# Twenty attention heads as one pipeline, with the gate projections set between their steps and the branch projections behind the last head

## The chip, the cores and the metric

The kernel runs on one core of a Trainium2 chip. Its compute engines each work through a queue of their own: TensorE (PE in the profile, its weight loads PEld) multiplies matrices, VectorE (DVE) and ScalarE (ACT) work on elements, GpSimd (POOL) clears buffers, and SyncE (SP) starts the weight transfers. An engine takes its instructions strictly in the order in which the program gives them, and waits on semaphores. The metric is the time of one execution on the device in microseconds (us); lower is better.

## The reference

The program is two transformer layers (an mLSTM layer and an HGRN2 layer with a mixture of experts) followed by a third block, for 256 tokens of width 1024 in float32. The change concerns the third block alone:

```
h = rms_norm(x, g_mix);  proj = h @ w_in
q_m, k_m, v_m, q_f, k_f, v_f, f_logit, q_c, a_m, a_f, a_c = split(proj)
y_m = moba_attention(...)      # 8 heads of 64; with 256 tokens it is plain causal attention
y_f = fox_attention(...)       # 8 heads of 64, causal, with a forget bias on the scores
y_c = memory_attention(...)    # 4 heads of 128 over 256 memory rows, not causal
merged = (sigmoid(a_m) * (y_m @ w_br_moba)
          + sigmoid(a_f) * (y_f @ w_br_fox)
          + sigmoid(a_c) * (y_c @ w_br_mem))
x = x + merged @ w_out
```

`a_m`, `a_f` and `a_c` are three projections of `h`, each 1024 x 1024 (the gate projections). Each `y` has width 512, so a branch projection is 512 x 1024.

## The kernel before

**Weights.** All large products keep float32 accuracy by splitting both operands in a high and a low part. Weights come in units of 1 MB (128 partitions x 2048 elements; a 1024 x 512 piece is two units) through three buffers `raw`. ScalarE rounds a unit to its high part (`hi`, L516, into `whi`), VectorE subtracts that from the unit (`lo`, L1252, into `wlo`), and TensorE runs three products for each 128 x 128 block (`three`, L813 to L815). `whi` and `wlo` hold three units; the split runs two units ahead of TensorE (`LEAD = 2`), so the `hi` of unit u + 2 waits until TensorE has used unit u - 1.

**The third block.** Each engine has its own straight list of instructions; the order written there is the order in which they run. After the query, key and value projections (7 x 2 units) come three attention stages, one for each branch, called MOBA, FOX and MEM here (8, 8 and 4 heads), and then 18 units: for each branch four units of its gate projection and two of its branch projection.

**One head.** TensorE computes the scores (L1172; FOX adds its bias in L1174, the causal mask is added in L1176). VectorE takes the row maxima (L1975 to L1977), ScalarE the exponentials with their sums (L780). VectorE divides by the sums (L1954 to L1956), TensorE transposes the probabilities (L1186), VectorE copies them out of PSUM (L1966), and TensorE multiplies the values with them (L1198, L1200). When all heads of a 128-row tile of `y` are done, VectorE splits it into a high and a low part (L1986, L1987). In a step, TensorE issues the scores of head s, the transposes of head s - 1 and the values of head s - 2; VectorE issues the division of head s - 1, the copy of head s - 2 and the maxima of head s. The pipeline is drained at the end of each branch.

**PSUM.** It has eight banks of 128 x 512, taken as four pairs that go round. A head's scores and transposes use one pair, an output tile another one; TensorE waits for the fourth last pair to be free (`ps_free`).

**Gates.** VectorE copies a gate projection out of PSUM (L1997), ScalarE turns it into a sigmoid (L787), and VectorE multiplies the branch projection with it (L2008) and adds it to the sum (L2010). The sum is transposed (L1211) and multiplied with `w_out`.

Of the kernel before, what the change touches and what calls it, by code (L numbers as in the profile page):

```python
# [23 lines left out]
SEQ, D = 256, 1024  # L24
# [43 lines left out]
PAIR_FFN2 = PAIR_ATT + 12 + 12 + 8 + 12 + 2 + 2 + 2  # L68
# [15 lines left out]
def t_bank_s(gh):  # L84

    b = 0 if gh < A_HEADS else 1 if gh < 2 * A_HEADS else 2
    i = gh - BRANCHES[b][0]
    before = max(0, i - 2) if b == 2 else max(0, (i - 1) // 2)
    return 2 * ((PAIR_ATT + 12 * b + i + before) % 4)
# [32 lines left out]
def build(nc, t, out):  # L122
# [4 lines left out]
    with ctx:  # L127
# [95 lines left out]
        b_raw, b_sig = sem("b_raw"), sem("b_sig")  # L223
# [42 lines left out]
        sg = tok(Z[:, 0:2048])  # L266
# [76 lines left out]
        def _(sp):  # L343
# [96 lines left out]
            for b in range(3):  # L440
                m_matrix(w, w_in2, A_COL + D * b, 2)
                m_matrix(w, w_br[b], 0, 2, 4)
# [27 lines left out]
        def _(act):  # L470
# [65 lines left out]
            def second_half(scale=None, shift=None, split=True):  # L536
# [5 lines left out]
                for k in range(4):  # L542
                    src = ps[:, bank + k // 2, SEQ * (k % 2):SEQ * (k % 2) + SEQ]
                    if scale is None:
                        ins = act.activation(AF[:, 4 + k, :], src, ACT.Copy)
# [226 lines left out]
            for gh0, heads, dh, causal, fox in BRANCHES:  # L772
                for i in range(heads):
                    gh = gh0 + i
# [9 lines left out]
            for b in range(3):  # L784
# [16 lines left out]
        def _(pe):  # L801
# [354 lines left out]
            for b, (gh0, heads, dh, causal, fox) in enumerate(BRANCHES):  # L1156
# [3 lines left out]
                s_bank = {}  # L1160
                o_bank = {}
                n0 = 128 if causal else 256
                for step in range(heads + 2):
                    if step < heads:
                        h = step
                        s_bank[h] = bank = pair(w)
                        assert bank == t_bank_s(gh0 + h)
                        ro, kt = dh * (h % per), h // per
                        q, k = qT[ro:ro + dh, kt, :], kT[ro:ro + dh, kt, :]
                        for i, (c0, n) in enumerate(((0, n0), (n0, 256))):  # L1170
                            o = ps[:, bank, c0:c0 + n]
                            ins = pe.matmul(o, q[:, 128 * i:128 * (i + 1)], k[:, 0:n], start=True, stop=not causal)  # L1172
                            if fox:
                                pe.matmul(o, fox_l[:, h, 128 * i:128 * (i + 1)], fox_r[:, 0:n], start=False, stop=False)  # L1174
                            if causal:
                                ins = pe.matmul(ps[:, bank, c0 + n - 128:c0 + n], identb[:, :], maskb[:, 0, :],  # L1176
                                                start=False, stop=True)
                        ins.then_inc(t_s, 1)
                    if 1 <= step <= heads:
                        h = step - 1  # L1180
                        bank = s_bank[h] + 1
                        pe.wait_ge(t_p, gh0 + h + 1)
                        p = prb[:, (gh0 + h) % 2, :]
                        cuts = ((0, 0), (128, 128), (256, 256)) if causal else ((0, 0), (256, 128), (128, 256), (384, 384))
                        for c_in, c_out in cuts:
                            ins = pe.transpose(ps[:, bank, c_out:c_out + 128], p[:, c_in:c_in + 128], ident)  # L1186
                        ins.then_inc(t_tp, 1)
                    if step >= 2:
                        h = step - 2
                        ro, kt = dh * (h % per), h // per  # L1190
                        if kt not in o_bank:
                            o_bank[kt] = pair(w)
                        bank = o_bank[kt]
                        pe.wait_ge(t_pt, gh0 + h + 1)
                        p = pts[:, (gh0 + h) % 2, :]
                        v = mkv[:, 1] if b == 2 else qkv[:, 3 * b + 2]
                        q0 = 128 if causal else 0
                        pe.matmul(ps[ro:ro + dh, bank, 0:256], v[:, 0, dh * h:dh * (h + 1)], p[:, 0:256],  # L1198
                                  start=True, stop=False)
                        pe.matmul(ps[ro:ro + dh, bank, q0:256], v[:, 1, dh * h:dh * (h + 1)], p[:, 256:512 - q0],  # L1200
                                  start=False, stop=True).then_inc(t_o, 1)
            pe.wait_ge(t_y, 12)
            for b in range(3):
                m_matrix(w, 2)
                m_matrix(w, 2, 4, HH, HL, 4 * b)
# [19 lines left out]
        def _(dve):  # L1225
# [766 lines left out]
            for b in range(3):  # L1992
# [8 lines left out]
                for c in range(2):  # L2001
                    if c == 1:
                        los(w, 1)
# [47 lines left out]
```

## Time and profile before

| | us |
|---|---|
| median of 3 runs | 1781.2 (1779.49 to 1790.2) |
| profiled execution, span from first to last instruction | 1781.3 |
| attention of the third block, from its first score to the first gate product | 89.3 (1348.24 to 1437.54) |
| the 18 gate and branch units | 98.1 (1437.54 to 1535.60) |

The profiled execution has no time of its own beside its span, and the span lies 0.1 us from the median of the runs, so sums made on the span are taken as they are. A row of the timeline gives start and length of an instruction (or of several alike), and in brackets how long its engine sat idle before it and what it waited for. Matmuls overlap, so their rate is read from start to start.

### The profile page before, as it was taken

To read this page: it belongs to the slowest core of one execution; us is meant where nothing else is said; L and a number is where in the kernel's file an instruction comes from. 1 tells how busy PE (TensorE), PEld (TensorE's weight loads), DVE (VectorE), ACT (ScalarE), POOL (GpSimd) and SP (SyncE) were. 2 spreads that over 40 slices of the span, in tenths; PEclk is the share of its full clock that TensorE was granted. 3 is DMA by queue.
4 is the path that set the end of the run, shared out by engine and by line. 5 is a ranking of instruction groups with operands and counts; after the bars stand their busy time and mean duration, and the time that the engine had idled before them with its cause. 6 is when DMAs were issued, how large, how long until landed. Compare 5 with 4: busy or idle time off the path is not lost.

```text
span 1781.3 us, 20714 instructions
## 1 busy us (share of the span) xinstructions
PE 1539.1 (86%) x8072; PEld 1300.5 (73%) x8072; DVE 1249.3 (70%) x1271; ACT 772.1 (43%) x765; POOL 9.6 (1%) x11
## 2 busy tenths in 40 slices
PE   1887779898898776699999999987997899879998
PEld 0874569797797675588778887776774578769896
DVE  5964778687555885388888888888795556544554
ACT  1232323333245423277777777774342233333332
POOL 0000000000000000000000000000000000000000
PEclk9996579999788888699999999998995899889999
DMA  8671549788344304189899898883251036435652
GB/s 305 226 254 50 183 158 307 259 299 303 118 135 139 106 1 160 29 278 320 300 310 323 300 324 297 311 289 104 100 186 36 1 102 206 144 116 160 210 169 98
DMA packets 195490, 343.55 MB, mean 193 GB/s; under 512 B 10496, under 2 KB 88928, under 8 KB 189280
## 3 DMA queue, kind: packets, MB, share of 16 engines
q1 hardware_dynamic: 189280, 339.76, 56.4%
q10 hardware_dynamic: 6144, 2.87, 0.6%
q8 instruction: 46, 0.75, 0.2%
q14 instruction: 20, 0.16, 0.0%
HBM read 341.56 MB, written 1.05 MB: 192 GB/s over the span
## 4 chain that ended last, share of the span: by engine, by line
PE 42%; DVE 10%; issue 4%; ACT 2%; DVEq 0%; ACTq 0%
PE ps L813 12%; PE ps L815 12%; PE ps L814 12%; DVE wlo L1252 2%; PE ps L923 1%; PE ps L971 1%; PE ps L1172 1%; ACT whi L516 1%; DVE acc L1769 1%; PE ps L1198 0%; ACT Z L780 0%; DVE Z L1903 0%; DVE Z L1901 0%; DVE col L1898 0%; DVE acc L1926 0%
## 5 line engine op out<-in xcount | busy, mean ns | idle before, releaser
L1252 DVE TENSOR_TENSOR wlo<-raw,whi 128x2048 fp32r<-128x2048 f32 (+2 forms) x220 | 480.4, 2193 | 227.9 <-ACT whi L516 222.0
L516 ACT ACTIVATE whi<-raw 128x2048 fp32r<-128x2048 f32 (+2 forms) x220 | 402.7, 1835 | 444.4 <-PE ps L815 306.7
L813 PE MATMUL ps<-whi,AH 128*128 128x512 f32 (+1 forms) x848 | 336.4, 397 | 44.2 <-DVE wlo L1252 24.3
L814 PE MATMUL ps<-wlo,AH 128*128 128x512 f32 (+1 forms) x848 | 330.2, 389 | 0.0
L815 PE MATMUL ps<-whi,AL 128*128 128x512 f32 (+1 forms) x848 | 329.6, 389 | 0.0
L813 PE MATMUL ps<-AH,whi 128*128 128x256 f32 x896 | 259.6, 290 | 17.3 <-DVE AL L1335 9.3
L814 PE MATMUL ps<-AL,whi 128*128 128x256 f32 x896 | 258.3, 288 | 0.0
L815 PE MATMUL ps<-AH,wlo 128*128 128x256 f32 x896 | 258.2, 288 | 0.0
L813 PEld LDWEIGHTS ps<-whi,AH 128*128 128x128 f32 x848 | 163.8, 193 | 84.4 <-issue 41.5
L813 PEld LDWEIGHTS ps<-AH,whi 128*128 128x128 f32 x896 | 177.2, 198 | 19.7 <-issue 17.3
L815 PEld LDWEIGHTS ps<-whi,AL 128*128 128x128 f32 x848 | 163.4, 193 | 30.3
L814 PEld LDWEIGHTS ps<-wlo,AH 128*128 128x128 f32 x848 | 163.8, 193 | 28.8 <-issue 0.5
L814 PEld LDWEIGHTS ps<-AL,whi 128*128 128x128 f32 x896 | 177.2, 198 | 0.1
L815 PEld LDWEIGHTS ps<-AH,wlo 128*128 128x128 f32 x896 | 176.9, 197 | 0.0
L813 PE MATMUL ps<-whi,HH 128*128 128x512 f32 x400 | 159.6, 399 | 9.5 <-DVE wlo L1252 9.5
L815 PE MATMUL ps<-whi,HL 128*128 128x512 f32 x400 | 157.1, 393 | 0.0
L814 PE MATMUL ps<-wlo,HH 128*128 128x512 f32 x400 | 157.1, 393 | 0.0
L1275 DVE SCALAR_TENSOR_TENSOR acc<-raw,cond,acc 128x2048 f32<-128x2048 f32 x48 | 112.8, 2349 | 14.9 <-DMA raw<-in_ada_w 12.8
L1252 DVE TENSOR_TENSOR wlo<-acc,whi 128x2048 fp32r<-128x2048 f32 (+1 forms) x48 | 101.5, 2115 | 27.2 <-ACT whi L516 24.5
L516 ACT ACTIVATE whi<-acc 128x2048 fp32r<-128x2048 f32 (+1 forms) x48 | 85.3, 1777 | 55.8 <-PE ps L815 55.0
L813 PEld LDWEIGHTS ps<-whi,HH 128*128 128x128 f32 x400 | 76.0, 190 | 26.4 <-issue 9.8
L815 PEld LDWEIGHTS ps<-whi,HL 128*128 128x128 f32 x400 | 75.9, 190 | 16.3
(307 smaller groups left out, 1618.6 us busy)
## 6 DMA issues: line engine op xcount, KB each, us to landing
raw<-in_ada_w SPq DMA_DIRECT2D x48, 1024.0 KB, 5.2
raw<-in_w_in SPq DMA_DIRECT2D x26, 1024.0 KB, 5.1
raw<-in_moe_w_up SPq DMA_DIRECT2D x24, 1024.0 KB, 7.2
raw<-in_h_w_in SPq DMA_DIRECT2D x16, 1024.0 KB, 5.3
raw<-in_moe_w_gate SPq DMA_DIRECT2D x16, 1024.0 KB, 6.8
raw<-in_moe_w_down SPq DMA_DIRECT2D x16, 1024.0 KB, 5.5
acc<-in_moe_w_down SPq DMA_DIRECT2D x16, 1024.0 KB, 7.1
raw<-in_m_w_in SPq DMA_DIRECT2D x12, 1024.0 KB, 5.6
```

Source lines behind the costliest of these rows:

```text
L516: act.activation(whi[:, h, 0:n], raw_at[s][:, 0:n], ACT.Copy).then_inc(w_hi, 1)
L813: pe.matmul(o, sh, mh, start=first, stop=False)
L814: pe.matmul(o, sh, ml, start=False, stop=False)
L815: return pe.matmul(o, sl, mh, start=False, stop=last)
L923: ins = pe.matmul(ps[:, bank + k // 2, SEQ * (k % 2):SEQ * (k % 2) + 128 * tiles], TS[:, i, 512 * q + 128 * k:512 * q + 128 * (k + 1)], ch ...
L971: ins = pe.matmul(ps[:, bank + i, :], place[:, j, 128 * i:128 * (i + 1)], e_out[:, j, 512 * c:512 * c + 512], start=j == 0, stop=j == tile ...
L1172: ins = pe.matmul(o, q[:, 128 * i:128 * (i + 1)], k[:, 0:n], start=True, stop=not causal)
L1252: dve.tensor_tensor(wlo[:, h, 0:n], raw_at[s][:, 0:n], whi[:, h, 0:n].bitcast(fp), ALU.subtract)\
L1275: dve.scalar_tensor_tensor(acc[:, chunk, :], raw_at[s], cond[:, k:k + 1], acc[:, chunk, :], ALU.mult, ALU.add).then_inc(ada_used, 1)
L1769: dve.tensor_tensor(e_hid[:, c % 2, 0:tiles, 0:n], e_hid[:, c % 2, 0:tiles, 0:n], ps[:, bank:bank + tiles, 0:n], ALU.mult).then_inc(e_prod, 1)
```

## The change

- The three attention stages become one pipeline of 22 slots over 20 heads, with no drain between branches. Slot s issues on TensorE the scores of head s, half a gate unit (12 of its 24 products), the transposes of head s - 1 and the values of head s - 2. Slots 0 and 1 hold two halves each, the other 20 slots one half each: 12 gate units in all.
- A unit's `hi` and `lo` are issued in the slot that holds its first half: on ScalarE behind that slot's exponentials, on VectorE behind its maxima. These are slots 0 and 1 and every even slot from 2 to 20.
- Scores and transposes use two pairs of banks in turn (0 to 3), outputs banks 4 and 5, all gate projections banks 6 and 7. The scores of head s wait until the copy of head s - 2 is done (`t_pt`).
- The sigmoid becomes half of tanh(a/2) + 1: ScalarE takes the tanh straight from PSUM, VectorE's merge is one instruction (tanh + 1, times the branch projection), and the factor 0.5 goes into the copy of the transposed sum.
- The six branch units follow the last head, on three pairs of banks.

```diff
+PAIR_FFN2 = PAIR_ATT + 12 + 2 + 2 + 2
...
+ATT_UNITS = (gate_units(0) + gate_units(1) + gate_units(2)
+             + branch_units(0) + branch_units(1) + branch_units(2))
+ATT_HALVES = (2, 2) + (1,) * 20
+ATT_SLOTS = len(ATT_HALVES)
+ATT_INSIDE = sum(ATT_HALVES) // 2
...
+def att_bank(u):
+
+    return 6 if u < ATT_INSIDE else (0, 2, 6)[(u - ATT_INSIDE) % 3]
...
+    return 2 * (gh % 2)
+
+
+def t_bank_o(n):
+
+    return 4 + n % 2
...
+            first_unit = w.unit - LEAD
+            for slot in range(ATT_SLOTS + 1):
+                if slot < N_HEADS:
...
-            for b in range(3):
-                his(w, 4)
-                act.wait_ge(b_raw, b + 1)
-                act.activation(sg, sg, ACT.Sigmoid).then_inc(b_sig, 1)
-                his(w, 2)
-            second_half()
+                for u, i in att_halves(slot) if slot < ATT_SLOTS else [(u, 0) for u in range(ATT_INSIDE, len(ATT_UNITS))]:
+                    if i == 0:
+                        hi(w)
+                    kind, b, c, k0 = ATT_UNITS[u]
+                    if i == 1 and kind == "g" and k0 == 4:
+                        act.wait_ge(w_used, first_unit + u + 1)
+                        act.activation(gate_at[b][c], ps[:, att_bank(u):att_bank(u) + 2, :], ACT.Tanh, scale=0.5)\
+                           .then_inc(g_tanh, 1)
+                        act.wait_ge(g_tanh, 2 * b + c + 1)
+                        act.sem_inc(ps_free, 1)
+            second_half(factor=0.5)
...
+            def scores(gh):
+
+                b, h = HEAD_OF[gh]
+                _, _, dh, causal, fox = BRANCHES[b]
                 per = 128 // dh
...
+                at_least(pe, t_pt, gh - 1)
+                bank = t_bank_s(gh)
...
+            for slot in range(ATT_SLOTS):
+                halves = att_halves(slot)
+                if slot < N_HEADS:
+                    scores(slot)
+                stream_half(*halves[0])
+                if 1 <= slot <= N_HEADS:
+                    prob_transposes(slot - 1)
+                for half_ in halves[1:]:
+                    stream_half(*half_)
+                if slot >= 2:
+                    head_values(slot - 2)
+            for u in range(ATT_INSIDE, len(ATT_UNITS)):
+                for i in range(TT):
+                    stream_half(u, i)
...
+            def merge(u):
+
+                _, b, c, _ = ATT_UNITS[u]
+                dve.wait_ge(g_tanh, 2 * b + c + 1)
+                dve.wait_ge(w_used, first_unit + u + 1)
+                bank = att_bank(u)
+                cut = slice(512 * c, 512 * c + 512)
+                dst = TS[:, :, cut] if b == 0 else tok(flatA[:, 0:1024])
+                free(w, dve.scalar_tensor_tensor(dst, gate_at[b][c], 1.0, ps[:, bank:bank + 2, :], ALU.add, ALU.mult))
+                if b:
+                    link(dve.tensor_tensor(TS[:, :, cut], TS[:, :, cut], dst, ALU.add))
+
+            def stream(u, i):
+
+                kind, _, _, k0 = ATT_UNITS[u]
+                if i == 0:
+                    lo(w)
+                elif kind == "b":
+                    merge(u)
+                elif k0 == 4:
+                    w.next_pair()
+
+            for slot in range(ATT_SLOTS):
+                if 1 <= slot <= N_HEADS:
+                    normalise_probs(slot - 1)
+                if slot >= 2:
+                    copy_probs(slot - 2)
+                if slot < N_HEADS:
+                    score_max(slot)
+                if slot - 3 in OUT_LAST:
+                    split_values(slot - 3)
+                for u, i in att_halves(slot):
+                    stream(u, i)
+            split_values(N_HEADS - 1)
```

Three places show what stands in a row before and now. An engine's rows give the line, the instruction, out<-in, and in brackets the semaphores that it waits for.

VectorE before, one step in the middle of the MOBA heads: division, copy, maxima, and the next step follows at once.

```order
L1954 RECIPROCAL col<-col 128x2 [waits t_exp]
L1955 TENSOR_SCALAR Z<-Z,col 128x128 [waits vec_step]
L1956 TENSOR_SCALAR Z<-Z,col 128x256
L1966 COPY GB<-ps 128x384 [waits t_o,t_tp]
L1975 TENSOR_REDUCE col<-ps 128x1 [waits t_pt,t_exp,t_s]
L1976 TENSOR_REDUCE col<-ps 128x1
L1977 TENSOR_SCALAR col<-col 128x2 [waits vec_step]
L1986 CAST HH<-ps 128x256 [waits t_o]
```

VectorE now, from the maxima of an even slot to the copy of the next one.

```order
L2060 TENSOR_REDUCE col<-ps 128x1 [waits t_exp,t_s]
L2061 TENSOR_REDUCE col<-ps 128x1
L2062 TENSOR_SCALAR col<-col 128x2 [waits vec_step]
L2071 CAST HH<-ps 128x256 [waits t_o]
L2072 TENSOR_TENSOR HL<-ps,HH 128x256 [waits vec_step]
L1340 TENSOR_TENSOR wlo<-raw,whi 128x2048 [waits w_hi]
L2040 RECIPROCAL col<-col 128x2 [waits t_exp]
L2041 TENSOR_SCALAR Z<-Z,col 128x128 [waits vec_step]
L2042 TENSOR_SCALAR Z<-Z,col 128x256
L2050 COPY GB<-ps 128x384 [waits t_o,t_tp]
```

The `lo` of a weight unit (L1340, L1252 before) has moved between the maxima of one slot and the division and copy of the next.

ScalarE before, at the end of the attention: the last head's exponentials, then the splits of four units, then the table load and the first sigmoid.

```order
L780 ACTIVATE Z,col<-ps,col 128x256 [waits t_tp,t_max]
L780 ACTIVATE Z,col<-ps,col 128x256
L516 ACTIVATE whi<-raw 128x2048 [waits w_used,raw_full2]
L516 ACTIVATE whi<-raw 128x2048 [waits w_used,raw_full0]
L516 ACTIVATE whi<-raw 128x2048 [waits w_used,raw_full1]
L516 ACTIVATE whi<-raw 128x2048 [waits w_used,raw_full2]
L787 ACT_TABLE_LOAD
L787 ACTIVATE Z<-Z 128x2048 [waits b_raw]
```

ScalarE now, in two slots in the middle of the MOBA heads and the start of a third.

```order
L823 ACTIVATE Z,col<-ps,col 128x128 [waits t_tp,t_max]
L823 ACTIVATE Z,col<-ps,col 128x256
L557 ACTIVATE whi<-raw 128x2048 [waits w_used,raw_full2]
L823 ACTIVATE Z,col<-ps,col 128x128 [waits t_tp,t_max]
L823 ACTIVATE Z,col<-ps,col 128x256
L833 ACTIVATE Z<-ps 128x1024 [waits w_used]
L823 ACTIVATE Z,col<-ps,col 128x128 [waits g_tanh,t_tp,t_max]
```

The `hi` of a unit (L557, L516 before) stands behind the exponentials of its slot, and the tanh (L833) behind those of every fourth slot, with no table load between.

TensorE before, in the middle of the MOBA heads: transposes and values of earlier heads, then the next scores, which wait for a pair of banks.

```order
L1186 MATMUL ps<-cst,Z 128x128 [waits t_p]
L1186 MATMUL ps<-cst,Z 128x128 x2
L1198 MATMUL ps<-GB,Z 64x256 [waits t_pt,ps_free]
L1200 MATMUL ps<-GB,Z 64x128
L1172 MATMUL ps<-acc 128x128 [waits ps_free]
L1176 MATMUL ps<-maskb,identb 128x128
L1172 MATMUL ps<-acc 128x256
```

TensorE now, at the same place; behind the scores follow the twelve products of a half gate unit, of which the first is shown.

```order
L1236 MATMUL ps<-cst,Z 128x128 [waits t_p]
L1236 MATMUL ps<-cst,Z 128x128 x2
L1251 MATMUL ps<-GB,Z 64x256 [waits t_pt]
L1253 MATMUL ps<-GB,Z 64x128
L1220 MATMUL ps<-acc 128x128 [waits t_pt]
L1224 MATMUL ps<-maskb,identb 128x128
L1220 MATMUL ps<-acc 128x256
L861 MATMUL ps<-whi,AH 128x512
```

The scores (L1220) now wait for the copy of the head two before them, and the gate products (L861 to L863) stand behind the scores.

## Rows read from the trace of the kernel before

**Rows 1.** The page: the span of the profiled execution.

```profile
span 1781.3 us, 20714 instructions
```

**Rows 2.** Busy time by stage: MOBA, FOX, MEM, the 18 units; PEclk is granted clock.

```profile
1348.24:1384.74 36.50, 35.62 (x104) 19.15 (x104) 18.14 (x62) 7.30 (x32) 0.00 (x0) 0.50 0.00 1
1384.74:1416.96 32.22, 27.98 (x138) 16.91 (x137) 18.98 (x64) 7.30 (x32) 0.00 (x0) 0.97 0.00 1
1416.96:1437.54 20.58, 14.23 (x49) 9.87 (x48) 13.47 (x38) 5.88 (x17) 0.00 (x0) 0.80 0.00 1
1437.54:1535.60 98.06, 98.06 (x432) 81.03 (x432) 56.65 (x32) 39.28 (x21) 0.00 (x0) 1.00 0.55 178
```

**Rows 3.** Timeline of ScalarE and VectorE: one weight unit's split, and what follows.

```profile
1495.42 1.90 ACT L516 ACTIVATE whi<-raw 128x2048 fp32r<-128x2048 f32 x1
1497.34 2.29 DVE L1252 TENSOR_TENSOR wlo<-raw,whi 128x2048 fp32r<-128x2048 f32 x1 [3.84 <-ACT whi L516]
1499.55 1.22 DVE L2008 TENSOR_TENSOR AF<-ps,Z 128x1024 f32<-128x1024 f32 x1
```

**Rows 4.** Timeline of TensorE: one step of a MOBA head, at the lower clock.

```profile
1358.54 0.79 PE L1172 MATMUL ps<-acc 64*128 64x128 f32 x2
...
1360.72 0.85 PE L1186 MATMUL ps<-cst,Z 128*128 128x128 f32 x3
...
1362.97 0.79 PE L1172 MATMUL ps<-acc 64*128 64x128 f32 x2
```

**Rows 5.** Timeline of TensorE: one step of a FOX head, at the full clock.

```profile
1393.47 0.48 PE L1172 MATMUL ps<-acc 64*128 64x128 f32 x2
...
1395.58 0.50 PE L1186 MATMUL ps<-cst,Z 128*128 128x128 f32 x3
...
1396.80 0.49 PE L1172 MATMUL ps<-acc 64*128 64x128 f32 x2
```

**Rows 6.** Timeline of TensorE: values, scores, transposes, values of MEM heads.

```profile
1425.41 0.60 PE L1198 MATMUL ps<-GB,Z 128*128 128x256 f32 x2
...
1426.28 1.03 PE L1172 MATMUL ps<-acc 128*128 128x256 f32 x4
1428.24 0.66 PE L1186 MATMUL ps<-cst,Z 128*128 128x128 f32 x4 [0.93 <-DVE Z L1956]
1428.93 0.67 PE L1198 MATMUL ps<-GB,Z 128*128 128x256 f32 x2
```

**Rows 7.** Timeline of VectorE and ScalarE: the softmax of FOX heads.

```profile
1394.55 0.17 DVE L1954 RECIPROCAL col<-col 128x2 f32<-128x2 f32 x1 [0.98 <-ACT Z L780]
...
1395.22 0.55 DVE L1966 COPY GB<-ps 128x384 f32<-128x384 f32 x1
1395.98 0.29 DVE L1975 TENSOR_REDUCE col<-ps 128x1 f32<-128x128 f32 x1 [0.21 <-DVE GB L1966]
...
1396.84 0.37 ACT L780 ACTIVATE Z<-ps,col 128x128 f32<-128x128 f32 x1 [2.32 <-DVE col L1977]
...
1397.79 0.17 DVE L1954 RECIPROCAL col<-col 128x2 f32<-128x2 f32 x1 [0.98 <-ACT Z L780]
```

**Rows 8.** Timeline: from the last branch product to the transposes of the sum.

```profile
1535.37 0.39 PE L815 MATMUL ps<-whi,HL 128*128 128x512 f32 x1
1536.92 1.22 DVE L2008 TENSOR_TENSOR AF<-ps,Z 128x1024 f32<-128x1024 f32 x1
...
1539.51 3.68 PE L1211 MATMUL ps<-cst,TS 128*128 128x128 f32 x16 [3.75 <-DVEq L2012]
```

**Rows 9.** Timeline of TensorE, HGRN2 layer: blocks of 32 products with idle time between.

```profile
618.30 3.84 PE L1075 MATMUL ps<-Z 128*128 128x128 f32 x32
625.60 5.46 PE L1075 MATMUL ps<-AF 128*128 128x128 f32 x32 [3.46 <-DVE AF L1667]
...
640.14 3.84 PE L1075 MATMUL ps<-Z 128*128 128x128 f32 x32 [1.80 <-DVE Z L1667]
```

**Rows 10.** Busy time of a stretch that follows 3.46 us without TensorE work.

```profile
1271.71:1279.00 7.29, 6.84 (x20) 5.45 (x21) 7.00 (x5) 1.06 (x1) 0.00 (x0) 0.53 0.53 180
```

More of the change, by code:

```diff
@@ L67, with gate_units, branch_units, att_halves @@
 PAIR_ATT = PAIR_MOE + E_PAIRS * N_EXPERTS + 2 + 2 + 2 + 7 + 1 + 6
-PAIR_FFN2 = PAIR_ATT + 12 + 12 + 8 + 12 + 2 + 2 + 2
+PAIR_FFN2 = PAIR_ATT + 12 + 2 + 2 + 2
+HEAD_OF = tuple((b, h) for b, (_, n, _, _, _) in enumerate(BRANCHES) for h in range(n))
+N_HEADS = len(HEAD_OF)
+OUT_OF = tuple(4 * b + (h * BRANCHES[b][2]) // 128 for b, h in HEAD_OF)
+OUT_LAST = {max(g for g in range(N_HEADS) if OUT_OF[g] == n): n for n in range(12)}
+def gate_units(b):
+    return tuple(("g", b, c, k0) for c in range(2) for k0 in (0, 4))
+def branch_units(b):
+    return tuple(("b", b, c, 0) for c in range(2))
+ATT_UNITS = (gate_units(0) + gate_units(1) + gate_units(2)
[3 more added lines that the diff above has]
+ATT_INSIDE = sum(ATT_HALVES) // 2
+assert ATT_SLOTS == N_HEADS + 2 and len(ATT_UNITS) == ATT_INSIDE + 6
+def att_halves(slot):
+    done = sum(ATT_HALVES[:slot])
+    return [divmod(x, 2) for x in range(done, done + ATT_HALVES[slot])]
+def att_bank(u):
+    return 6 if u < ATT_INSIDE else (0, 2, 6)[(u - ATT_INSIDE) % 3]
 FEATURE_TPS = (4, 6, 8, 10, 12, 14, 16, 24, 26)
@@ L534, in _, with second_half @@
             halves_set = [0]
-            def second_half(scale=None, shift=None, split=True):
+            def second_half(scale=None, shift=None, split=True, factor=1.0):
                 n = halves_set[0]
@@ L771, in _ @@
                     root(2 * (512 // NORMED[n][2]))
-            for gh0, heads, dh, causal, fox in BRANCHES:
-                for i in range(heads):
-                    gh = gh0 + i
+            first_unit = w.unit - LEAD
+            for slot in range(ATT_SLOTS + 1):
+                if slot < N_HEADS:
+                    gh = slot
+                    _, _, dh, causal, _ = BRANCHES[HEAD_OF[gh][0]]
                     act.wait_ge(t_max, gh + 1)
@@ new lines, in scores, with prob_transposes @@
+                ins.then_inc(t_s, 1)
+            def prob_transposes(gh):
+                causal = BRANCHES[HEAD_OF[gh][0]][3]
+                bank = t_bank_s(gh) + 1
+                pe.wait_ge(t_p, gh + 1)
+                p = prb[:, gh % 2, :]
+                cuts = ((0, 0), (128, 128), (256, 256)) if causal else ((0, 0), (256, 128), (128, 256), (384, 384))
+                for c_in, c_out in cuts:
+                    ins = pe.transpose(ps[:, bank, c_out:c_out + 128], p[:, c_in:c_in + 128], ident)
+                ins.then_inc(t_tp, 1)
@@ new lines, in _, with stream_half @@
+            unit_at = {}
+            def stream_half(u, i):
+                kind, b, c, k0 = ATT_UNITS[u]
+                if i == 0:
+                    if kind == "b":
+                        pe.wait_ge(t_y, 4 * b + 4)
+                    if k0 == 0:
+                        p, _ = w.next_pair()
+                        pe.wait_ge(ps_free, p if u < ATT_INSIDE else p - 2)
+                    n, unit_at[u] = w.next_unit()
+                    pe.wait_ge(w_lo, n + 1)
+                wh = whi[:, unit_at[u], :].rearrange("p (k n) -> p k n", k=4)
+                wl = wlo[:, unit_at[u], :].rearrange("p (k n) -> p k n", k=4)
+                sh, sl, s0, kts = (AH, AL, k0, KT) if kind == "g" else (HH, HL, 4 * b, 4)
+                for k in range(4):
+                    ins = three(ps[:, att_bank(u) + i, :], sh[:, s0 + k, 128 * i:128 * (i + 1)],
+                                sl[:, s0 + k, 128 * i:128 * (i + 1)], wh[:, k, :], wl[:, k, :],
+                                k0 + k == 0, k0 + k == kts - 1)
+                if i == 1:
+                    ins.then_inc(w_used, 1)
@@ L1991, in _ @@
[L1991 to L2010 removed]
+            first_unit = w.unit - LEAD
@@ L2011, in _ @@
+            split_values(N_HEADS - 1)
+            for u in range(ATT_INSIDE, len(ATT_UNITS)):
+                stream(u, 0)
+                stream(u, 1)
             counts["ts"] += 1
             dve.sem_inc(ts_ready, 1)
-            to_features(w)
+            to_features(w, factor=0.5)
             first_unit = w.unit - LEAD
```

186 lines of the change are left out of this document (68 added, 118 removed).

## The prediction

> **What bounds the kernel now.** I went from the span [rows 1] to busy time by stage [rows 2], and from there into the timelines of the third block, because the change touches nothing else. Its two parts differ. In the 18 gate and branch units TensorE is busy for 98.06 of 98.06 us at the full clock: it is the bound there, and the vector and scalar work (56.65 and 39.28 us) lies beside it. In the 89.3 us of attention TensorE is the bound only for the MOBA heads (35.62 busy of 36.50 us), and there the granted clock is 0.50, its lower level of 1.2 GHz, so the heads take twice their time. FOX runs at 0.97 with 4.2 us idle; MEM at 0.80 with 6.4 us idle, mostly waiting for the chain maxima, exponentials, division, copy. What can be gained here is therefore about 18 us of low clock in MOBA and some 14 us of idle time, low clock and drains in the other two.
>
> **What the new order costs TensorE.** All prices at the full clock. Half a gate unit is 98.06 / 18 / 2 = 2.72 us [rows 2]. A MOBA head: scores (1360.72 - 1358.54) / 2 = 1.09, transposes and values (1362.97 - 1360.72) / 2 = 1.13, halved because these rows stand at half the clock [rows 4]. A FOX head: scores 2.11, transposes and values 1.22 [rows 5]. A MEM head: scores 1.03, transposes 0.69, values 0.87 [rows 6]. A slot in which TensorE never waits thus takes 4.94 us (MOBA), 6.05 (FOX), 5.31 (MEM).
>
> **The wait that it adds.** In an even slot VectorE stands at `lo`, which waits for `hi`, which stands on ScalarE behind the slot's exponentials. Queued behind `lo` on VectorE are the division of this head and the copy of the head before it; and the next slot's scores wait for that copy, with the gate products queued behind the scores on TensorE. So the scores of one slot and those of the next are joined by one chain: maxima 0.86, exponentials 0.95, division 0.67, copy 0.55 [rows 7], and between exponentials and division now `hi` 1.92 and `lo` 2.21 [rows 3]. That is 7.16 us behind the end of the scores, and 0.2 for hand-overs (0.21 lies between the end of a copy and the next maxima in [rows 7]). From scores to scores an even slot takes 1.09 + 7.36 = 8.45 us (MOBA), 9.47 (FOX), and in MEM 8.7, with 0.3 estimated for its wider tiles (512 columns against 384). TensorE has 4.94, 6.05 and 5.31 us of work there: it waits 3.4 to 3.5 us. In an odd slot there is no `lo`, the chain is scores + 3.2 us, and TensorE is the bound.
>
> Sum of the stage. Slots 0 and 1: the second head's scores begin after 1.09 + 4 x 1.36 = 6.5 us, its chain takes 8.45, together 15.0. Slots 2 to 7: 3 x (8.45 + 4.94) = 40.2. Slots 8 to 15: 4 x (9.47 + 6.05) = 62.1. Slots 16 to 19: 2 x (8.7 + 5.31) = 28.0. Slots 20 and 21 hold no scores: 2 x 2.72 + 0.69 + 2 x 0.87 = 7.9. In all 153.2 us. Before, the attention and the same 12 gate units took 89.3 + 12 x 5.45 = 154.7. The pipeline gains 1.5 us: the nine waits (30.9 us) eat what the interleaving brings.
>
> **The clock.** Two prices, both bounded only. At its start the stage runs at the lower clock, as MOBA does now. Dense products bring the clock back; the stretch of [rows 10] needed 7.29 us at 0.53 for that, which loses 7.29 x 0.47 = 3.4 us, and a block in [rows 9] loses 5.46 - 3.84 = 1.6. I take 2.5 us. Then the nine waits. After 3.46 us idle the block of products in [rows 9] needs 5.46 instead of 3.84 us; after 1.80 us idle it needs 3.84. Another idle time of 3.46 us was followed by [rows 10], 3.4 us lost. The new waits are of just that length, and what follows each is an odd slot, in which TensorE is the bound, so nothing hides a low clock. A wait thus costs from 0 (as after 1.80 us) to 3.4 us, and I take 2.1, nearer to [rows 9], where work and idle time alternate as they will here: 9 x 2.1 = 18.9 us, with ends 0 and 30.6.
>
> **Parts with one answer.** The six branch units follow the heads as six of the 18 units do now: 32.7 us before and after. VectorE has for each `lo` 2.21, merge 1.22, addition 1.23: 4.7 of 5.45 us. The one-instruction merge is not in this trace; it lies between one pass of 1.22 [rows 3] and two, 2.45, where VectorE would need 5.9 us and cost 6 x 0.4 = 2.6 us; it reads the same bytes as the multiply now, so I take 1.22. At the end, the last merge now waits for a `lo`: products end at 1535.60, the merge starts at 1536.92 [rows 8]. In the new order that `lo` is done by then, which gains 1.3 us. The sigmoids (3 x 1.92), their table load and the six gate copies vanish from beside a TensorE that is busy without a gap: nothing. The tanh, half the columns of a `hi` and so about 1.0 us, must end before the next gate unit writes banks 6 and 7; transposes, values and the next scores (2.2 us or more) cover it; without that cover six of them would cost 6 us. The weight transfers keep up with a unit in 5.45 us now, at a DMA share of 0.55 [rows 2]; a unit in 10 us or more is easier. The factor 0.5 replaces a copy by a multiply of the same shape, taken at nothing; the most would be another pass, 1.2 us [rows 3].
>
> Sum: 1781.3 - 1.5 + 2.5 - 1.3 + 18.9 = 1799.9, say **1800 us**, 1.05% above the 1781.3 of the span, which is the median to 0.1 us.
>
> **The rivals.** (a) *The clock holds.* The waits are there, but two dense halves frame each of them, and the clock doesn't fall, as it doesn't after 1.80 us in [rows 9]. Then 1781.3 - 1.5 + 2.5 - 1.3 = 1781: no change. For it: the FOX heads keep 0.97 with 13% idle. Against: after two idle times of 3.46 us it fell. This is also the case that ends on the other side of my forecast: the price of a wait decides, and below 2.0 us each the result lies within 1%.
>
> (b) *The waits don't form.* If the split's 4.13 us did not stand in the chain, it would be scores + 3.2 us, shorter than every slot, and TensorE would run through: 24 x 2.72 + 8 x 2.22 + 8 x 3.33 + 4 x 2.59 = 120.1 us instead of 154.7, which with start and end gives 1781.3 - 34.6 + 2.5 - 1.3 = 1748. For it: on VectorE the work of an even slot (3.0 + 2.2 us) fits in TensorE's time, so busy time alone shows no bound. Against: `lo` is ahead of the division in VectorE's order, and an engine doesn't pass a waiting instruction. It decides from the point where exponentials, `hi` and `lo` end before TensorE has finished its slot, 3.4 us earlier than I find. The Trainium skill speaks for this rival: its page "Perfetto Trace Analysis", section "Optimization Strategy", says that where the busiest engine changes over time, interleaving such regimes may improve a kernel. The rows agree that there are two regimes; the rule says nothing of where the split lands in the order.
>
> (c) *The clock stays low.* If it fell at each wait and never rose between them, as in MOBA, where 35.62 us busy did not raise it, every slot would be TensorE's at twice its time: 2 x 120 = 240 us against 153, some 1850 us with a rest for the waits. For it: [rows 2], MOBA. Against: dense products as those of the gate halves bring it back within 7 us in [rows 10]. In part (two odd slots low after each wait) it gives 1815 to 1850.
>
> **How the numbers follow.** Forecast, waits and falling clock, 1791 to 1812: 0.52. (a) with the small terms, 1777 to 1791: 0.28. (b): 0.12. (c): 0.08. The range takes the forecast and (a), 1777 to 1812, and leaves out 0.20; its upper end is the sum with 30.6 us for the nine waits. Over 1% slower means above 1799.1 and over 1% faster below 1763.4; 1% is about what a measurement of this kernel can tell from no change. A little over half of the forecast's interval lies above 1799.1: 0.28, with (c) 0.36 slower. (b) is faster: 0.12. The rest, 0.52, is within 1%.
>
> **What would show it.** In the profile of the changed kernel: nine idle times of 3 to 4 us on TensorE before scores, of every second slot, released by VectorE's copy; `lo` starting at the end of a `hi` that starts at the end of the exponentials; the stage from first score to first branch product at some 175 us, or 155 if the clock holds; granted clock in it near 0.85; odd slots longer than 5 to 6 us right behind a wait; no gap before the last merge. I would be wrong if the idle times were absent (then (b)), if they were there and the clock full (then (a)), or if TensorE waited at the gate products, for the tanh or for `wlo`, which I count as covered.

## The result

| | before | after |
|---|---|---|
| median of 4 runs each | 1780.35 us | 1798.65 us (1793.64 to 1804.28) |
| ratio | 1 | 1.012, 95% interval 1.0089 to 1.0151 |
| span of the profiled execution | 1781.3 us | 1802.4 us |

The changed kernel is slower by about 1.2%. The profiled execution after is the slowest of its four runs, so single parts below are compared profile against profile. The time came where the forecast put it, in the third block between its first score and its first branch product. The busy time by stage of the kernel after has these two rows, for the pipeline and for the six branch units behind it (columns as in [rows 2]: length, then busy time and instructions of PE, PEld, DVE, ACT and POOL, then granted clock, DMA share, GB/s).

```profile
1349.20:1524.38 175.18, 146.13 (x577) 105.17 (x577) 76.57 (x174) 46.02 (x98) 0.00 (x0) 0.85 0.22 72
1524.38:1557.30 32.92, 32.92 (x146) 27.01 (x144) 24.39 (x16) 12.05 (x7) 0.00 (x0) 1.00 0.48 162
```

The pipeline takes 175.2 us. Before, the attention and the same 12 gate units took 154.7. TensorE is busy in 146.13 of the 175.18 us, so 29.05 us are idle, and no other engine is close to being full: what limits the stage is a chain, not an engine. The chain of waits, for TensorE from 1340 to 1560 us, names it (time in all, times, longest).

```profile
PE ps L1220 <- DVE GB L2050: 29.1, 10, 3.6
PE ps L1188 <- DVE Z L1991: 7.7, 1, 7.7
PE ps L1220 <- DVEq L2016: 1.5, 1, 1.5
```

All the idle time of the stage is one kind of wait: scores (L1220) that wait for VectorE's copy of the transposed probabilities (L2050). The other two rows lie ahead of the first score. No gate product waits for `wlo`, and none for the tanh. The timeline of one even slot, slot 10, and of the odd one behind it shows how the wait comes about: first TensorE's scores, transposes and values, then ScalarE and VectorE.

```profile
1432.68 0.49 PE L1220 MATMUL ps<-acc 64*128 64x128 f32 x2
...
1437.61 0.49 PE L1236 MATMUL ps<-cst,Z 128*128 128x128 f32 x3
1438.02 0.65 PE L1251 MATMUL ps<-GB,Z 128*64 128x256 f32 x2
1438.51 0.38 PE L1253 MATMUL ps<-GB,Z 128*64 128x128 f32 x2
1442.07 0.49 PE L1220 MATMUL ps<-acc 64*128 64x128 f32 x2 [3.18 <-DVE GB L2050]
...
1436.57 0.20 ACT L823 ACTIVATION_READ_ACCUMULATOR Z<-ps,col 128x1 f32 x1
1436.66 1.91 ACT L557 ACTIVATE whi<-raw 128x2048 fp32r<-128x2048 f32 x1
...
1438.60 2.29 DVE L1340 TENSOR_TENSOR wlo<-raw,whi 128x2048 fp32r<-128x2048 f32 x1 [2.00 <-ACT whi L557]
1440.81 0.16 DVE L2040 RECIPROCAL col<-col 128x2 f32<-128x2 f32 x1
...
1441.47 0.55 DVE L2050 COPY GB<-ps 128x384 f32<-128x384 f32 x1
```

Read it from the end. The scores at 1442.07 start as the copy ends (1441.47 + 0.55 = 1442.02). The copy is behind the division (from 1440.81), the division behind `lo` (1438.60), `lo` starts as `hi` ends (1436.66 + 1.91 = 1438.57), and `hi` starts as the exponentials end. The transposes which the copy reads were issued at 1437.61, so the copy could have run about three microseconds earlier: in VectorE's list it stood behind `lo` and the next head's division, and needs neither. These are the links of [rows 3] and [rows 7], joined.

What the waits do to the clock is read from the busy time of an even slot and of the odd slot behind its wait.

```profile
1414.40:1423.79 9.39, 6.21 (x30) 4.33 (x30) 4.92 (x10) 2.72 (x5) 0.00 (x0) 0.96 0.02 2
1423.79:1432.68 8.89, 8.89 (x29) 6.02 (x29) 2.06 (x7) 1.93 (x5) 0.00 (x0) 0.66 0.34 116
```

The even slot lasts 9.39 us, 6.21 of them busy, at 0.96 of the full clock. In the odd slot TensorE never waits, but the clock is at its lower level for part of it (0.66 on average, where the two levels are 0.5 and 1), and work that took 6.21 us in the even slot takes 8.89. The end of the block answers to [rows 8].

```profile
1557.03 0.39 PE L863 MATMUL ps<-whi,HL 128*128 128x512 f32 x1
1557.52 1.22 DVE L2082 SCALAR_TENSOR_TENSOR AF<-Z,ps 128x1024 f32<-128x1024 f32 x1 [0.63 <-PE ps L863]
...
1560.16 3.28 PE L1299 MATMUL ps<-cst,TS 128*128 128x128 f32 x16 [2.75 <-issue]
```

The last merge starts 0.1 us behind the last product, and TensorE stands idle for 2.75 us there instead of 3.75. The merge in one instruction takes 1.22 us, as the multiply did.

### The profile page after: what moved, and what is told of

Read it like the earlier page. It is cut to its first block, busy times and chain, and to the rows that moved or that the text cites. A ratio compares the mean times of both kernels' runs of the same rounds, so it can differ in the third digit from the quotient of the medians.

```text
span 1802.4 us, 20679 instructions
## 1 busy us (share of the span) xinstructions
PE 1543.5 (86%) x8072; PEld 1306.6 (72%) x8072; DVE 1241.4 (69%) x1265; ACT 770.6 (43%) x767; POOL 9.6 (1%) x11
## 4 chain that ended last, share of the span: by engine, by line
PE 42%; DVE 10%; issue 4%; ACT 3%; DVEq 0%; ACTq 0%
PE ps L861 12%; PE ps L862 11%; PE ps L863 11%; DVE wlo L1340 4%; ACT whi L557 2%; PE ps L1220 2%; PE ps L971 1%; PE ps L1019 1%; PE ps L1222 1%; DVE acc L1857 1%; DVE Z L1991 0%; DVE Z L1989 0%; DVE col L1986 0%; ACT Z L823 0%; DVE acc L2014 0%
## 5 line engine op out<-in xcount | busy, mean ns | idle before, releaser
L1340 DVE TENSOR_TENSOR wlo<-raw,whi 128x2048 fp32r<-128x2048 f32 (+2 forms) x220 | 480.4, 2193 | 222.3 <-ACT whi L557 216.7
L557 ACT ACTIVATE whi<-raw 128x2048 fp32r<-128x2048 f32 (+2 forms) x220 | 402.7, 1835 | 422.5 <-PE ps L863 276.1
L861 PE MATMUL ps<-whi,AH 128*128 128x512 f32 (+1 forms) x848 | 347.8, 410 | 43.9 <-DVE wlo L1340 25.0
L862 PE MATMUL ps<-wlo,AH 128*128 128x512 f32 (+1 forms) x848 | 336.9, 397 | 0.0
L863 PE MATMUL ps<-whi,AL 128*128 128x512 f32 (+1 forms) x848 | 335.5, 396 | 0.0
L861 PE MATMUL ps<-AH,whi 128*128 128x256 f32 x896 | 258.8, 289 | 16.8 <-DVE AL L1423 9.3
L863 PE MATMUL ps<-AH,wlo 128*128 128x256 f32 x896 | 257.7, 288 | 0.0
L861 PEld LDWEIGHTS ps<-whi,AH 128*128 128x128 f32 x848 | 168.6, 199 | 86.4 <-issue 44.0
L863 PEld LDWEIGHTS ps<-whi,AL 128*128 128x128 f32 x848 | 167.6, 198 | 32.3
L861 PEld LDWEIGHTS ps<-AH,whi 128*128 128x128 f32 x896 | 176.6, 197 | 19.2 <-issue 17.4
L862 PEld LDWEIGHTS ps<-wlo,AH 128*128 128x128 f32 x848 | 168.6, 199 | 29.6 <-issue 0.5
L863 PEld LDWEIGHTS ps<-AH,wlo 128*128 128x128 f32 x896 | 176.4, 197 | 0.0
L861 PE MATMUL ps<-whi,HH 128*128 128x512 f32 x400 | 159.7, 399 | 10.4 <-DVE wlo L1340 10.4
L863 PE MATMUL ps<-whi,HL 128*128 128x512 f32 x400 | 157.2, 393 | 0.0
L1340 DVE TENSOR_TENSOR wlo<-acc,whi 128x2048 fp32r<-128x2048 f32 (+1 forms) x48 | 101.5, 2115 | 27.3 <-ACT whi L557 24.5
L557 ACT ACTIVATE whi<-acc 128x2048 fp32r<-128x2048 f32 (+1 forms) x48 | 85.3, 1777 | 55.9 <-PE ps L863 55.3
L861 PEld LDWEIGHTS ps<-whi,HH 128*128 128x128 f32 x400 | 76.2, 191 | 27.4 <-issue 10.8
L863 PEld LDWEIGHTS ps<-whi,HL 128*128 128x128 f32 x400 | 76.0, 190 | 16.4
```

The source lines that it names most:

```text
L557: act.activation(whi[:, h, 0:n], raw_at[s][:, 0:n], ACT.Copy).then_inc(w_hi, 1)
L861: pe.matmul(o, sh, mh, start=first, stop=False)
L862: pe.matmul(o, sh, ml, start=False, stop=False)
L863: return pe.matmul(o, sl, mh, start=False, stop=last)
L1340: dve.tensor_tensor(wlo[:, h, 0:n], raw_at[s][:, 0:n], whi[:, h, 0:n].bitcast(fp), ALU.subtract)\
```

## The experiments

The theory: the added waits come from the split's place in the chain between scores and scores, and cost twice, by themselves and by the clock that falls behind them. Rivals: two pairs of banks are too few, whatever stands in the chain; or the waits would cost the same without a fall of the clock, or the clock without waits. The ratios are against runs of the kernel before on the same chip, with medians of 1781.3 us beside e1 to e4 and 1779.11 beside e5 to e8. In all runs "stage" is the time from the first score to the first branch product. "Lost to the clock" is TensorE's busy time in the stage, less products that were added, less the 124.7 us that the same work takes in e5, where nothing waits (e5's own start at a low clock is in the 124.7).

| run | median us (range) | ratio to before, 95% | stage us | clock in it | waits for the copy, us |
|---|---|---|---|---|---|
| after | 1798.65 (1793.64 to 1804.28) | 1.0089 to 1.0151 | 175.2 | 0.85 | 29.1 (10) |
| e1 | 1752.94 (1749.05 to 1757.56) | 0.977 to 0.989 | 125.6 | 0.98 | 0.7 (1) |
| e2 | 1762.4 (1757.67 to 1774.8) | 0.9829 to 0.9966 | 136.2 | 0.98 | 10.7 (9) |
| e3 | 1751.61 (1745.77 to 1756.93) | 0.9751 to 0.9875 | 125.2 | 0.98 | none |
| e4 | 1783.42 (1780.42 to 1789.33) | 0.9987 to 1.0039 | 157.9 | 0.97 | 2.1 (3) |
| e5 | 1744.67 (1742.88 to 1747.5) | 0.9751 to 0.9829 | 124.7 | 0.98 | none |
| e6 | 1805.24 (1802.37 to 1811.04) | 1.0091 to 1.018 | 184.0 | 0.74 | 22.9 (18) |
| e7 | 1774.58 (1765.53 to 1779.38) | 0.9926 to 0.9977 | 153.1 | 0.82 | none |
| e8 | 1786.27 (1781.76 to 1792.65) | 1.0009 to 1.0061 | 163.2 | 0.93 | 14.9 (9) |

**e1: `lo` behind the division and the copy.** VectorE keeps each `lo` back until the next slot's division and copy are issued; nothing else changes.

```diff
+            waiting = []
             for slot in range(ATT_SLOTS):
                 ...
+                for u, i in waiting:
+                    stream(u, i)
+                waiting = att_halves(slot)
                 ...
-                for u, i in att_halves(slot):
-                    stream(u, i)
+            for u, i in waiting:
+                stream(u, i)
```

> VectorE's subtraction (lo) of an even slot moves behind the division and copy of the next slot; hi and all else stay. Theory of the chain (hi and lo stand between the exponentials of one slot and the copy on which the next scores wait): the chain is scores + 3.2 us in every slot, shorter than TensorE's 4.9 to 6.1 us, so the nine waits go (29 us), the clock stays up (18 us), the stage from first score to first branch product takes about 126 us instead of 175, and the time is near 1750 us, faster than the kernel before. Rival, too few score banks (two pairs instead of four that go round): the order of lo changes little, waits of 2 to 3 us stay, the time lies within 1% of the changed kernel (1790 to 1805). Rival, the narrow products of the heads keep the clock low whatever the waits: the waits go, the clock stays near 0.8, the stage takes some 145 us, 1770.

The busy time of its stage and, below, the timeline of one even slot on VectorE and TensorE:

```profile
1344.90:1470.53 125.63, 124.91 (x576) 91.45 (x577) 77.06 (x174) 45.86 (x98) 0.00 (x0) 0.98 0.29 93
```

```profile
1410.87 0.56 DVE L2050 COPY GB<-ps 128x384 f32<-128x384 f32 x1 [0.57 <-PE ps L1236]
1411.35 2.29 DVE L1340 TENSOR_TENSOR wlo<-raw,whi 128x2048 fp32r<-128x2048 f32 x1
...
1411.56 0.48 PE L1220 MATMUL ps<-acc 64*128 64x128 f32 x2
```

The copy now waits only for the transposes, `lo` runs behind it beside the scores, and TensorE is busy in 124.91 of 125.63 us. The same 12 `lo`, at the same 2.29 us each, cost 50 us less in another place of the list. VectorE's work was never the bound.

**e2: `hi` ahead of the slot's exponentials.** The other half of the split leaves the chain; `lo` stays where the change put it.

```diff
+                for u, i in att_halves(slot) if slot < ATT_SLOTS else []:
+                    if i == 0:
+                        hi(w)
                 ...
-                    if i == 0:
+                    if i == 0 and slot == ATT_SLOTS:
                         hi(w)
```

> ScalarE's rounding (hi) of an even slot moves ahead of that slot's exponentials; lo stays where it is. Theory of the chain: hi (1.92 us) leaves the chain, and lo (2.21) runs beside the exponentials (0.95) instead of behind them; left is scores + maxima 0.86 + output split 0.9 where there is one + lo 2.21 + division 0.67 + copy 0.55, so waits of 0.6 to 1.4 us stay, nine of them, some 10 us, too short to bring the clock down each time. Stage 135 to 147 us, time 1762 to 1772. Rival, too few score banks: no change, 1790 to 1805. Rival, narrow products hold the clock low: waits shrink, clock near 0.8, 1780 or above.

ScalarE has the time for it: behind the `hi` of slot 10 it still waits 1.08 us for the maxima. With 1.9 us less in the chain, nine waits are left of 1.2 us on average, as the row of the waits says:

```profile
PE ps L1223 <- DVE GB L2053: 10.7, 9, 1.4
```

Eight waits of 3.2 to 3.6 us and two shorter ones became nine of 1.1 to 1.4, and the clock does not fall behind these: it is 1.00 in every slot behind one, and 0.98 in the stage, as in e1. So nearly the whole loss of clock (TensorE is busy for 125.5 us in the stage, against 124.7 in e5), and 63% of the idle time, go with one instruction moved on ScalarE.

**e3: scores wait for the exponentials, not for the copy.** A pair of banks holds a head's scores in one bank and its transposes in the other. The scores of head s overwrite the bank that the exponentials of head s - 2 have read; the copy of that head reads the other. So the wait for the copy belongs to the transposes.

```diff
             def scores(gh):
                 ...
-                at_least(pe, t_pt, gh - 1)
+                at_least(pe, t_exp, gh - 1)
...
             def prob_transposes(gh):
                 ...
+                at_least(pe, t_pt, gh - 1)
                 pe.wait_ge(t_p, gh + 1)
```

> hi and lo stay where the change put them; only the junction is cut: the scores of head s wait for the exponentials of head s - 2, which have read that bank, and the wait for the copy of head s - 2 moves to the transposes of head s, which write the bank that the copy reads. Theory of the chain: the even slot's 7.2 us now run beside TensorE's odd slot; VectorE's loop over two slots is some 10.3 us against 9.9 (MOBA), 12.1 (FOX) and 10.6 (MEM) of TensorE, so hardly any wait is left: stage about 126 us, 1750 us. The banks rival agrees here (the banks are then used for longer); it parts from the chain in the two runs that move lo and hi. If the gate banks or the tanh were the cause, nothing would change (1790 to 1805), with waits at the gate products.

Here `hi` and `lo` stand exactly where the change put them, and no score waits for a copy any more; one other wait is left in the stage, of a gate product for the release of its banks behind a tanh, 0.4 us. The chain was cut at its other end. e1 and e3 remove the wait and e2 shortens it, each at another link, and the banks are the same two pairs in all three. So two pairs are enough, once the program calls them free in time; e3 by itself would not tell this from too few banks, but e1 and e2 do. Whether more pairs would have taken the wait away as well was not run.

**e4 and e8: waits filled with products.** Behind the values of every even slot from 2 to 18, TensorE gets products of 128 x 512 that write into the bank of the next scores, which overwrite them; the chain is untouched. e4 has 13 of them, about the length of a wait, and e8 six, about half of it.

```diff
+FILL = 13
...
                 if slot >= 2:
                     head_values(slot - 2)
+                if slot >= 2 and slot % 2 == 0 and slot + 1 < N_HEADS:
+                    for _ in range(FILL):
+                        pe.matmul(ps[:, t_bank_s(slot + 1), :], AH[:, 0, 0:128],
+                                  AH[:, 0:2, :].rearrange("p k t -> p (k t)"), start=True, stop=True)
```

> As the changed kernel, but behind the values of each even slot from 2 to 18 TensorE runs 13 more products of 128 x 512 (2.96 us at the full clock) into the scores bank that the next scores overwrite, so it is busy while it would wait; nothing else moves. It adds 117 products and removes no wait. Theory that half the loss is the clock: the nine waits stay as they are for the program, but the clock stays up, the stage takes about 157 us instead of 175 and the time falls by some 18 us to about 1781, although there is more work. If the clock is not brought down by the idle time (narrow products instead), the clock and the time stay as they are, 1795 to 1805.

> As the fourth run with 6 products instead of 13 in each of the nine waits, so that 1.4 us of each wait are filled and some 1.9 us stay idle. If the clock falls for idle times of over 3 us only (after 1.80 us it did not in the HGRN2 layer of the kernel before), it is as good as the fourth run, 1780 to 1787. If each idle microsecond costs its share, it lies halfway, 1788 to 1794. If the clock is not brought down by idle time, it is as the changed kernel, but the fourth run has spoken against that.

The timeline of e4 has the filling in the place of the wait, and the scores behind it; the busy time of its stage follows.

```profile
1410.90 3.26 PE L1293 MATMUL ps<-AH 128*128 128x512 f32 x13
1414.16 0.49 PE L1221 MATMUL ps<-acc 64*128 64x128 f32 x2
```

```profile
1343.80:1501.74 157.94, 155.80 (x693) 114.05 (x694) 76.56 (x174) 46.05 (x98) 0.00 (x0) 0.97 0.25 80
```

In e8 a wait of 1.60 us is left behind the six products:

```profile
1408.93 1.66 PE L1293 MATMUL ps<-AH 128*128 128x512 f32 x6
1412.20 0.48 PE L1221 MATMUL ps<-acc 64*128 64x128 f32 x2 [1.60 <-DVE GB L2055]
...
1414.28 0.78 PE L862 MATMUL ps<-whi,AH 128*128 128x512 f32 x1
```

```profile
1342.90:1506.14 163.24, 148.32 (x631) 107.10 (x631) 76.59 (x174) 46.04 (x98) 0.00 (x0) 0.93 0.24 77
```

e4 does 117 products more than the changed kernel and is 15 us faster (1798.65 - 1783.42), its stage 17.2 us shorter; some 18 had been expected. Scores come no earlier after each `lo`; what differs is the clock, 0.97 against 0.85. Lost to the clock are 146.1 - 124.7 = 21.4 us in the changed kernel, 148.3 - 9 x 1.66 - 124.7 = 8.7 in e8, and 155.8 - 9 x 3.26 - 124.7 = 1.8 in e4. Where it is lost is read slot by slot.

In the changed kernel the eight slots behind the waits of 3.18 to 3.57 us take 1.6 to 3.0 us longer than the same slots of e5, 2.4 on average. Another 1.7 us are lost in slot 2, behind a wait of 1.23 us (its row has 0.80 for the clock); the same slot is slow in e4 and e8 (0.83 and 0.80), where that wait is not filled, and it is nearly all that e4 loses.

```profile
1367.10:1375.69 8.59, 6.96 (x26) 4.92 (x26) 4.17 (x8) 2.71 (x5) 0.00 (x0) 0.80 0.39 122
```

In e8 the clock falls in the four odd FOX slots, each behind a wait of 1.60 or 1.61 us, and each loses 1.6 us; the row at 1414.28, a gate product at 0.78 us, stands in the first of them. It does not fall behind two waits of 1.61 us in MOBA, nor behind those of 1.94 and 2.09 us in MEM. The first FOX slot and the first MEM slot behind such a wait:

```profile
1412.20:1419.90 7.70, 7.70 (x29) 5.52 (x29) 2.06 (x7) 1.93 (x5) 0.00 (x0) 0.78 0.40 134
1479.82:1484.94 5.12, 5.12 (x25) 3.90 (x25) 2.40 (x7) 2.05 (x5) 0.00 (x0) 1.00 0.53 196
```

So e8's 8.7 us are no price per microsecond of idle time, and the length of a wait alone does not decide whether the clock falls. The median of e8, 1786.27, lies in the interval that was expected if the clock fell for idle times of over 3 us only; the trace speaks against that reading, and the stage, 163.2 us, lies between those of e4 and of the changed kernel.

**e5: e2 and e3 together.** 

> The junction of the third run and the order of ScalarE of the second run together: the scores wait for the exponentials of head s - 2, and hi stands ahead of the exponentials. Theory of the chain: the third run already has no wait left but a rest of some us at the gate products, so little is left to gain: stage 124 to 125 us, time 1747 to 1752, not to be told from the first and third run. If the split were still bounding something there, a further 10 us would go.

```profile
1342.00:1466.66 124.66, 124.66 (x576) 91.56 (x577) 75.48 (x174) 45.20 (x97) 0.00 (x0) 0.98 0.31 101
```

TensorE is busy without a gap. The median, 1744.67, lies 7 to 8 us under those of e1 and e3, more than expected. The traces don't give that to the stage: from the first score to the end of the program it is 402.0 us in e5 (1744.0 - 1342.0), 402.3 in e1 and 402.2 in e3. The difference in the profiled runs lies ahead of the first score, which comes at 1342.0, 1344.9 and 1347.6 us, in code that these kernels share. e5 also ran on another chip than e1 and e3. So e1, e3 and e5 are not told apart here; each beats the kernel before, by 1.7 to 2.1%.

**e6 and e7: one pipeline, with no gate units between the heads.** All 12 gate units follow the last head, as before the change. e6 keeps the change's waits; e7 has e3's edit as well. Their stage holds the 12 gate units too, so it compares with 154.7 us.

```diff
-ATT_HALVES = (2, 2) + (1,) * 20
+ATT_HALVES = (0,) * 22
...
-    return 6 if u < ATT_INSIDE else (0, 2, 6)[(u - ATT_INSIDE) % 3]
+    return (0, 2, 6)[(u // 2 if u < 12 else u - 6) % 3]
```

> One part of the change alone: the 20 heads as one pipeline with its two pairs of score banks, but with no gate units between; the 12 gate units follow the last head, on three pairs of banks, then the six branch units. Theory of the chain: without gate products nothing covers scores + 3.2 us (MOBA 2.2 + 3.2 at the lower clock, FOX 2.1 + 3.2, MEM 1.0 + 3.5), where TensorE needs 4.4, 3.3 and 2.6: 8 x 5.4 + 8 x 5.3 + 4 x 4.5 + 5 = 109 us instead of 89.3, so this part by itself loses some 15 to 25 us, 1795 to 1810. Rival: the single pipeline by itself saves the two drains between the branches, some 8 us, 1773, and all loss of the change came with the gate units.

> As the sixth run, with the scores waiting for the exponentials of head s - 2 instead of its copy. Theory of the chain: MOBA is TensorE's again at the lower clock (4.4 us a head), FOX 3.4 (VectorE's loop of 3.2), MEM 3.7, and 5 us of start and drain: 82 us instead of 89.3, and the end is 1.3 us earlier: some 1772 to 1776. This is what one pipeline is worth without anything between the heads. If it came out near 1750, the gate units between the heads would bring nothing.

Of e6 the waits of TensorE for the copy, and the busy time from the first to the last scores:

```profile
PE ps L1220 <- DVE GB L2051: 22.9, 18, 2.3
```

```profile
1342.20:1454.60 112.40, 89.17 (x268) 50.92 (x269) 43.81 (x148) 17.68 (x76) 0.00 (x0) 0.58 0.00 1
```

There is no `hi` and no `lo` between these heads, and scores still wait 18 times for the copy, now because TensorE has so little work in a slot that the softmax alone is longer; the clock is at 0.58. Without the drains between the branches e6 is slower than the kernel before, whose heads took four pairs in turn. e7, with the wait at the exponentials, brings 1805.24 to 1774.58: its stage of 153.1 is 1.6 us under the 154.7. The pipeline over all heads by itself is thus worth next to nothing here: 0.9952 of the time of the kernel before (0.9926 to 0.9977). The busy time of e7's stage:

```profile
1343.90:1497.00 153.10, 147.84 (x577) 102.03 (x577) 76.86 (x176) 46.74 (x97) 0.00 (x0) 0.82 0.23 76
```

From e7 to e5, which differ in the gate halves between the steps (and in the place of `hi`, that has no meaning without them), the time goes from 1774.58 to 1744.67 and the stage from 153.1 to 124.7 us: interleaving is worth some 28 to 30 us here, once it does not lengthen the chain. Only 5.3 us of that are idle time (153.10 - 147.84). The other 23.2 us (147.84 - 124.66) are TensorE's time for the same products, at a granted clock of 0.82 against 0.98. So most of what the gate products between the heads bring is the higher clock.

## Why the prediction was right

- **The wait.** Right in place, cause and, in the main, number. Nine waits of 3.4 to 3.5 us were worked out; eight of 3.18 to 3.57 us stand before the scores of every second slot. A FOX slot with a `lo` lasts 9.39 us where 9.47 was worked out, a MOBA slot 8.56 (8.45) and a MEM slot 8.56 and 8.69 (8.7). e1, e2 and e3 show the three links that the step named: `lo` ahead of the copy, `hi` behind the exponentials, scores behind the copy. The other two waits are at the start. That of 1.23 us lies in slot 1, which holds two halves; the slot lasts 8.55 us, as worked out (8.45). That of 1.64 us is the ninth, in slot 2: the slot lasts 8.59 us (8.45), but TensorE fills 6.96 of them and not 4.94, since its clock is down at 0.80.
- **The clock.** Right, and the step that the result hung on. 0.85 was forecast and read, and a stage of 174.6 against 175.2. That the two come so close is luck in part, since the terms were off in ways that met. The idle time is 29.1 us, not 33.1 (153.2 - 120.1). TensorE's work without waits is 124.7 us in e5, not 120.1 + 2.5. The start is 2.8 us of that (9.38 us of the first slot at 0.70), close to the 2.5 taken; but a MOBA slot takes 5.28 us in e5, not the 4.94 whose scores, transposes and values had been halved from rows at the lower clock. A long wait costs 2.4 us of clock, not 2.1, and all waits together 21.4, not 18.9. [rows 9] and [rows 10] were a fair bound for the long ones: the idle times of 3.46 us there had cost 1.6 and 3.4 us, the new waits of 3.18 to 3.57 us cost 1.6 to 3.0.
- **A bound from one block.** That an idle time of 1.80 us costs nothing was read from one block of [rows 9]. The block between those shown took 5.47 us behind 1.81 us idle, at a granted clock of 0.69, and the next one 3.84 behind 1.80, at 1.00. That weakens what was said for rival (a), and agrees with e8, where the clock fell behind waits of 1.60 us.

```profile
632.87 5.47 PE L1075 MATMUL ps<-TS 128*128 128x128 f32 x32 [1.81 <-DVE TS L1667]
```

- **The chances.** The sum stood just above the line for more than 1% slower, and the chances gave 0.52 to a result within 1% and 0.36 to a slower one. The measured ratio, 1.012 (1.0089 to 1.0151), most likely lies beyond that line, in the case that was held less likely, though the time itself is 1.35 us from the 1800 of the forecast.
- **The small terms.** The end gained 1.0 us (3.75 - 2.75) where 1.3 was taken. The six branch units take 32.9 us against 32.7. The merge in one instruction is one pass of 1.22 us, the lower end. TensorE never waits for the tanh, which takes 1.02 us. Profile against profile the sum is +21.1 us instead of +18.6; 0.9 us of it lies ahead of the first score.
- **Rival (a), the clock holds.** e4 is this case, made by hand: 1783.4 against the 1781 worked out for it.
- **Rival (b), the waits don't form.** Its 1748 is close to what e1, e3 and e5 reach (1752.9, 1751.6, 1744.7), and its condition was the right one: `hi` and `lo` out of the chain, or the chain cut. The Trainium skill's page "Perfetto Trace Analysis", section "Optimization Strategy", says that interleaving regimes may improve a kernel; e7 against e5 agrees, with 30 us, and the change itself, at 1.012, shows that here it paid only once the chain did not grow with it. The same section says that one gap that repeats can mean too little SBUF or PSUM for the next tile. The repeated gap here ends with the release of a PSUM bank, yet e1 closes it with no bank more.
- **Rival (c), the clock stays low.** Its 1850 is too low by its own prices: 240 us for the stage in place of 154.7 makes some 1865 (1781.3 + 85.3 - 1.3). The clock does not stay low: it is back at 0.96 on average in the even slot from 1414.40 and at 1.00 in the one from 1432.68, each behind an odd slot of products without a gap.

What stays open: which waits the clock falls behind, and how soon. Waits of 1.1 to 1.4 us had almost no cost in e2, one of 1.23 us had in the changed kernel, and the wait of 1.64 us right after it had none (slot 3 runs at 1.00). In the changed kernel the scores right behind the wait that ends at 1442.07 still run at the full clock (0.49 us for two products), those behind the one that ends at 1423.79 do not (0.79).

## What to carry to other kernels

When work is interleaved to fill an engine, list for each engine what now stands in its order between two steps of the loop that was to be filled: a producer for a later unit (here `hi` and `lo`) must not stand between the instructions that the loop waits for. It belongs behind the last of them, as `lo` in e1, or where its engine would stand idle ahead of them, as `hi` in e2. Let each step wait for the last reader of the very bank that it overwrites, and not for a later event that happens to imply it. A wait of TensorE is paid twice where the clock falls behind it: in e2, which took away 18.4 of the 29.1 us of idle time, the stage got 39.0 us shorter.

## What the runs showed of the hardware

Eight idle times of 3.18 to 3.57 us, one before each second slot, cost 2.4 us each on average in clock beside themselves. Shorter ones had no steady price. In e8 four of 1.60 us cost 1.6 us each, two of 1.61 us and two of 1.94 and 2.09 us nothing; in e2 nine of 1.1 to 1.4 us cost almost nothing (125.5 us busy in the stage, against 124.7 without waits). Products whose result is overwritten can save time: 117 of them took 15 us off the time in e4, by keeping the clock at 0.97 in place of 0.85. The time at which the first score starts, behind code that no kernel here changes, lay between 1342.0 and 1349.2 us in the profiled runs; for an edit worth a few microseconds the stage tells more than the total.
